# Zero-padded queries: one full-row score matmul for both maps of differential attention

**Profiler page.** One profiled execution on the slowest core, in us unless ns is written; L12 is line 12 of the kernel. 1 busy time (PEld: TensorE's weight loads), 2 busy tenths in 40 slices (PEclk: granted clock), 3 DMA queues, 4 the chain that ended last, 5 costly groups with the idle time before them and its releaser, 6 DMA issues.

```text
span 3875.4 us, 90510 instructions; the slowest of 8 cores (3855.0 to 3875.4 us)
## 1 busy us (share of the span) xinstructions
PE 3738.9 (96%) x34254; PEld 2091.6 (54%) x34254; DVE 1414.8 (37%) x3498; ACT 2348.0 (61%) x2753; POOL 493.2 (13%) x455
## 2 busy tenths in 40 slices
PE   6999999999999999999999999999999979999997
PEld 2444444566666666666666666666444434444443
DVE  3455554322232332222323233223555534333333
ACT  1222222899999999999999999998111121222211
POOL 0000000000000000000000000000222214333335
PEclk7899999999999999999999999999999989999999
DMA  8999999420102002011020020000122153222221
GB/s 248 164 141 163 157 151 117 80 71 16 61 18 82 18 17 71 18 39 49 17 72 17 17 72 6 28 7 17 55 77 87 49 161 115 78 77 77 99 81 72
DMA packets 228724, 286.77 MB, mean 74 GB/s; under 512 B 109347, under 2 KB 187683, under 8 KB 222156
## 3 DMA queue, kind: packets, MB, share of 16 engines
q1 hardware_dynamic: 220304, 263.22, 30.9%
q10 hardware_dynamic: 7996, 17.75, 1.5%
HBM read 196.78 MB, written 84.16 MB: 72 GB/s over the span
## 4 chain that ended last, share of the span: by engine, by line
PE 89%; DVE 3%; DMA 3%; issue 2%; POOL 2%; ACT 1%; DVEq 0%; POOLq 0%; SPq 0%; ACTq 0%
PE ps L225 88%; POOL wX L239 1%; PE ps L228 1%; ACT PB L236 1%; DMA wX<-w_gate 1%; DMA ksb<-w_ada 1%; DMA uo<-w_ada 0%; DMA wX<-x_own 0%; DVE PB L239 0%; DMA out<-wX 0%; DVE wX L244 0%; DVE wX L247 0%; DVE TX L243 0%; DMA stgA<-w_in 0%; DVE XO L247 0%
## 5 line engine op out<-in xcount | busy, mean ns | idle before, releaser
L236 ACT ACTIVATE PB<-ps 128x1024 bf16<-128x1024 f32 (+1 forms) x2176 | 1964.3, 1066 | 35.2 <-PE ps L225 16.7
L225 PE MATMUL ps<-VT,PB 128*128 128x129 bf16 x16896 | 1351.0, 221 | 20.4 <-DVE PB L239 20.1
L225 PEld LDWEIGHTS ps<-VT,PB 128*128 128x128 bf16 x16896 | 971.3, 97 | 466.2 <-issue 452.7
L225 PE MATMUL ps<-QT,KT 64*128 64x256 bf16 x8704 | 844.0, 268 | 22.4 <-ACT PB L236 3.3
L225 PE MATMUL ps<-uTc,wX 128*128 128x512 bf16 x2560 | 559.1, 379 | 0.0
L239 DVE TENSOR_TENSOR PB<-PB,TPb 128x768 bf16<-128x768 bf16 (+2 forms) x376 | 144.4, 406 | 1015.0 <-ACT PB L236 1014.9
L225 PEld LDWEIGHTS ps<-QT,KT 64*128 64x128 bf16 x8704 | 295.6, 93 | 267.0 <-issue 60.0
L225 PEld LDWEIGHTS ps<-uTc,wX 128*128 128x128 bf16 x2560 | 250.2, 98 | 300.1
L239 POOL TENSOR_TENSOR MQ<-MQ,mhalf 128x2 f32<-128x2 f32 x128 | 90.8, 709 | 1951.9 <-DVE MQ L247 1951.9
L225 PE MATMUL ps<-uT,wk 128*128 128x512 bf16 x1024 | 236.9, 391 | 8.9 <-DVE uT L244 6.4
L225 PE MATMUL ps<-wv,uT 128*128 128x512 bf16 x1024 | 231.9, 388 | 6.2 <-DVE wv L250 4.4
(11 more groups left out here) (119 smaller groups left out, 2736.6 us busy)
## 6 DMA issues: line engine op xcount, KB each, us to landing
xt<-x_kv SPq DMA_DIRECT2D x16, 2048.0 KB, 17.5
stgW<-w_in SPq DMA_DIRECT2D x20, 1024.0 KB, 5.6
v_scr<-vsb SPq DMA_DIRECT2D x64, 260.0 KB, 17.8
VT<-v_scr SPq DMA_DIRECT2D x32, 520.0 KB, 9.5
kT_scr<-ksb SPq DMA_DIRECT2D x16, 1024.0 KB, 14.5
KT<-kT_scr SPq DMA_DIRECT2D x32, 512.0 KB, 9.1
uTc<-uT_scr SPq DMA_DIRECT2D x16, 1024.0 KB, 7.0
wX<-x_own ACTq DMA_DIRECT2D x32, 512.0 KB, 3.9
```

What stands on the lines that cost most here:

```text
L225: return lambda e: e.matmul(out, lhsT, rhs, start=start, stop=stop)
L236: return lambda e: e.activation(out, in_, func, **kw)
```

**Timings so far.**

| what | before |
| --- | --- |
| median of 3 runs (us) | 3873.69 (3868.68 to 3876.06) |
| profiled execution: time, span (us) | 3876.91, 3875.4 |
| TensorE (PE) matmul busy (us) | 3738.9, 96% |
| TensorE weight load (PEld) busy (us) | 2091.6, 54% |
| ScalarE (ACT) busy (us) | 2348.0, 61% |
| VectorE (DVE) busy (us) | 1414.8, 37% |
| exponentials (2176): busy (us), mean of one (ns) | 1964.3, 1066 |
| value matmuls (16896): busy (us), mean of one (ns) | 1351.0, 221 |
| score matmuls (8704): busy (us), mean of one (ns) | 844.0, 268 |

**Task.**

```python
# D_MODEL 1024, BATCH 4, SEQ 8192, 8 heads, head_dim d = 64, two q/k maps, values of 2d = 128
u = layer_norm(x) * (1 + scale) + shift
q, k, v, z_a, bg, cg, xin, z_c = split(u @ w_in)
# diff_attention, per head, causal, T5 bias shared by both maps:
s = einsum('bhiqd,bhikd->bhiqk', q * d**-0.5, k) + bias      # i = 0, 1: the two maps
p = softmax(where(causal, s, -1e30), axis=-1)
a = p[:, :, 0] - lam * p[:, :, 1]
o = einsum('bhqk,bhkd->bhqd', a, v)
# then RMS norm of o, gates, a gated convolution branch, output projection, post-norm
```

**Modification.** The query tile gets a second axis for the map. In the part for the first map the rows 64 to 127 are zero, in that for the second the rows 0 to 63; so one matmul over all 128 rows of a key block gives the scores of both maps, 512 columns side by side, and a unit has two score matmuls instead of four. Bank a of the score pair now holds key block a with both maps (before: map m with both key blocks), which makes the exponential's output contiguous. The padded tile is as large as the two query tiles together, is held once, and is reloaded by quarters for the next head while the present one still runs; the first head's order of strips is changed for that.

```diff
--- before.py
+++ after.py
@@ -359,7 +359,7 @@
         bgate = sp_("bgate", [128, 16])
         ccol = sp_("ccol", [128, 8])
 
-        QORD = [0, 11, 1, 10, 2, 9, 3, 15, 4, 14, 5, 13, 6, 12, 7, 8]
+        QORD = [0, 11, 1, 10, 15, 2, 14, 3, 13, 9, 12, 8, 4, 7, 5, 6]
         UORD = [x_ for y_ in range(8) for x_ in (15 - y_, y_)]
 
 
@@ -519,12 +519,17 @@
                          reads=mk_, writes=bk(*b) + [("uT", s, dmc)],
                          scale=scale1[:, dmc:dmc + 1], bias=modc[:, dmc:dmc + 1])
 
-            KT, VT, QT = [None, None], [None, None], [None, None]
+            KT, VT, QZ = [None, None], [None, None], [None]
+
+            def load_q(h, pc):
+                for m in range(2):
+                    rows = slice(64 * m, 64 * m + 64)
+                    sc.dma("sp", QZ[0][rows, 4 * pc:4 * pc + 4, m, :],
+                           qT_scr[h][rows, pc * 1024:(pc + 1) * 1024].rearrange("p (j x) -> p j x", j=4),
+                           reads=[("qT_scr", 2 * pc), ("qT_scr", 2 * pc + 1)], writes=[("QZ", pc, m)])
 
             def load_piece(h, pc):
                 hs = h % 2
-                sc.dma("sp", QT[hs][:, pc * 1024:(pc + 1) * 1024], qT_scr[h][:, pc * 1024:(pc + 1) * 1024],
-                       reads=[("qT_scr", 2 * pc), ("qT_scr", 2 * pc + 1)], writes=[("QT", hs, pc)])
                 sc.dma("sp", KT[hs][:, pc * 2048:(pc + 1) * 2048], kT_scr[h][:, pc * 2048:(pc + 1) * 2048],
                        reads=[("kT_scr", t) for t in range(4 * pc, 4 * pc + 4)], writes=[("KT", hs, pc)])
                 sc.dma("sp", VT[hs][:, pc * 16:(pc + 1) * 16, :], v_scr[h][:, pc * 16:(pc + 1) * 16, :],
@@ -644,16 +649,19 @@
         with mem.scope() as sbb:
             KT[0] = sbb("KT0", [128, S], BF16)
             VT[0] = sbb("VT0", [128, 64, 130], BF16)
-            QT[0] = sbb("QT0", [128, 4096], BF16)
+            QZ[0] = sbb("QZ", [128, 16, 2, 256], BF16)
             NPB = 7
             PB = [sbb(f"PB{i}", [128, 2, 2, 256], BF16) for i in range(NPB)]
-            for fam_, old_ in (("KT", ("xt",)), ("VT", ("xt", "stgA")), ("QT", ("stgA",))):
+            for fam_, old_ in (("KT", ("xt",)), ("VT", ("xt", "stgA")), ("QZ", ("stgA", "xn"))):
                 assert sc.alias[fam_] == set(old_), (fam_, sc.alias[fam_])
+            for m in range(2):
+                sc.add("dve", MSET(QZ[0][64 * m:64 * m + 64, :, 1 - m, :], 0.0), writes=[("QZ9", m)])
             for pc in range(3):
+                load_q(0, pc)
                 load_piece(0, pc)
             a_last(15)
+            load_q(0, 3)
             load_piece(0, 3)
-            QT[1] = sbb("QT1", [128, 4096], BF16)
             KT[1] = sbb("KT1", [128, S], BF16)
             VT[1] = sbb("VT1", [128, 64, 130], BF16)
             NE = 4
@@ -685,14 +693,12 @@
                 s = n % 2
                 hs = h % 2
                 c0 = 128 if u == 2 * jj + 1 else 0
-                qs = slice(jj * 256 + c0, (jj + 1) * 256)
                 for a in range(2):
                     kb = 2 * u + a
-                    for m in range(2):
-                        rows = slice(64 * m, 64 * m + 64)
-                        sc.add("pe", MM(PS[s][:, m * 512 + a * 256 + c0:m * 512 + a * 256 + 256],
-                                        KT[hs][rows, kb * 128:(kb + 1) * 128], QT[hs][rows, qs]),
-                               reads=[("KT", hs, kb // 16), ("QT", hs, jj // 4)], writes=bk(s, m))
+                    sc.add("pe", MM(PS[s][:, a * 512:(a + 1) * 512].rearrange("p (m x) -> p m x", m=2)[:, :, c0:256],
+                                    KT[hs][:, kb * 128:(kb + 1) * 128], QZ[0][:, jj, :, c0:256]),
+                           reads=[("KT", hs, kb // 16), ("QZ", jj // 4, 0), ("QZ", jj // 4, 1), ("QZ9", 0), ("QZ9", 1)],
+                           writes=bk(s, a))
 
             def stage2(n):
                 h, jj, u, st = units[n]
@@ -700,12 +706,22 @@
                 if jj == 14 and u == 4 and h + 1 < 8:
                     for pc in range(4):
                         load_piece(h + 1, pc)
+                if h + 1 < 8 and (jj, u) == ((8, 2) if h == 0 else (10, 2)):
+                    load_q(h + 1, 3)
+                    load_q(h + 1, 0)
+                if h > 0 and jj == 15 and u == 6:
+                    load_q(h, 2)
+                    load_q(h, 1)
                 p = n % NPB
                 pk = [("PB", p)]
                 c0 = 128 if u == 2 * jj + 1 else 0
-                src = PS[s][:].rearrange("p (m a x) -> p m a x", m=2, a=2)
-                dst = PB[p][:].rearrange("p a m x -> p m a x")
-                sc.add("act", ACTV(dst[:, :, :, c0:256], src[:, :, :, c0:256], AF.Exp), reads=[], writes=bk(s) + pk)
+                src = PS[s][:].rearrange("p (a m x) -> p a m x", m=2, a=2)
+                if c0 == 0:
+                    sc.add("act", ACTV(PB[p][:].rearrange("p a m x -> p (a m x)"), PS[s][:], AF.Exp), reads=[],
+                           writes=bk(s) + pk)
+                else:
+                    sc.add("act", ACTV(PB[p][:, :, :, c0:256], src[:, :, :, c0:256], AF.Exp), reads=[],
+                           writes=bk(s) + pk)
                 tk = ["TPb", "TPb0", "TPb3"]
                 if u == 2 * jj - 1:
                     tab = bass.AP(TPb, h * 256 + 128, [[2048, 128], [0, 2], [1, 64]])
```

**After the run.** Run time went up by 2.9%.

The kernel became slower: ratio 1.029 of the time after to the time before, 95% interval 1.021 to 1.037. The profiled execution took 3972.56 us, its slowest core 3970.1 us (before: 3876.91 and 3875.4). The median over all executions after, 4249.88 us, has some in it in which the cores of one die ran at a lower granted clock; the ratio leaves those out, and both profiles here are undisturbed (granted clock 0.988 to 0.990 over the cores after).

A forecast was written before the change was run, and what follows sets the result against it. The prediction took ScalarE's 0.917 us a unit to bound attention, with TensorE just under at 0.89 to 0.90. Half of at most 37 us saved, side work zero, gave 3858 us, range 3828 to 3894.

The forecast's parts named there:

- ScalarE's 0.917 us: Attention: exponentials on ScalarE bound each unit at about 0.917 us, before the change.
- TensorE's sum of 0.43 + 0.46 = 0.89 to 0.90 us: Attention unit after the change: two score matmuls 0.43 us, eight value matmuls 0.46, provided weight-change stalls vanish; under ScalarE's 0.917.
- 0.39 us with the pipeline's latency in it: Attention before the change: four 64-row score matmuls of 256 columns, overlapping, streamed in about 0.39 us.
- 546 exponentials in 500 us: Attention before the change: the exponential count read as 0.916 us a unit.
- The 0.92 us that the prediction read at a strip's end: Attention, strip's end: an exponential with scores ready at 914.68 ended at 916.09, 0.92 us after its predecessor; sign that ScalarE bounds.
- The prediction's case for a slower kernel: Attention: TensorE becomes last engine; stalls or exposed weight loads cost 0.01 us a unit, some 20 us: 3895 us; slower chance 0.27.
- half of 37 us: Attention: contiguous exponential write saves ScalarE at most 0.017 us x 2176 units = 37 us; half counted on.
- The side work: Padding clears, quarter reloads and new strip order: claimed off the path, counted as zero.

**Why the prediction was wrong.**

**The main cause.** Attention works in units of two key blocks by 256 queries. The kernel keeps two pairs of PSUM banks for their scores, and each pair goes round in a turn: TensorE writes the scores of a unit, ScalarE takes their exponential, and only then can TensorE write scores there again. Before the change four 64-row score matmuls overlapped in pairs and took 0.43 us from the first weight load to the last result; two full-row matmuls of 512 columns one after the other take 0.62. The turn grew from 1.71 us (without the time in which exponentials queued at ScalarE) to 1.91. Half of it, 0.955 us a unit, is above the 0.917 us that ScalarE needs, so this ring of hand-offs became the limit. In the profiled executions attention grew by 88.5 us on the slowest core, from 1998.1 to 2086.5. Of these, 59 lie between successive full-width exponentials (0.961 us apart on average, 0.930 before). The other 29 lie where a full exponential follows the half-width one that ends a strip of queries: there the turn of 1.91 less the 0.49 us of the half-width one leaves 1.42, and the median gap measured is 1.42, against 1.17 before. With a third pair of score banks the changed kernel took 0.9937 (0.9892 to 0.9983) of the time before the change, instead of 1.029; with four of the eight value matmuls pushed between the two score matmuls, and no work added, it took 1.0807.

**The step that failed.** The prediction held ScalarE's 0.917 us against TensorE's sum of 0.43 + 0.46 = 0.89 to 0.90 us and concluded that TensorE "hardly moves, and stays just under". Both numbers hold: with three pairs of score banks, ScalarE's queued exponentials end 0.917 us apart, and where TensorE doesn't wait its score blocks follow each other in 0.89, also after the change. But the larger of two engines' sums was the pace here only with enough banks between them. The prediction summed work and left out latency: the 0.2 us that the loss of overlap adds to one turn. It even set 0.39 us with the pipeline's latency in it beside 0.43 without; measured alike, from first weight load to last result, they are 0.43 and 0.62. The wait that it had no term for is that of TensorE for the bank pair.

**ScalarE's limit was read rightly, its slack not at all.** Before the change the exponentials did queue (1368 of them ended 0.916 to 0.919 us behind the one ahead). That 546 exponentials in 500 us make 0.916 as well is partly chance: this average mixes full ones 0.930 us apart, half-width ones at 0.49 and the full ones behind those at 1.17. The 0.92 us that the prediction read at a strip's end is the better sign. The ring's slack was 0.917 - 0.855 = 0.06 us a unit (0.855 is half of 1.71), 0.12 us a turn, and the change took 0.2. The prediction's case for a slower kernel named TensorE as the last engine and 0.01 us a unit; the direction was right, the mechanism and the size were not.

**The contiguous write** was to save half of 37 us, the whole of the predicted gain. (Half of 37 would give 3855 us, not the 3858 that was written; nothing hangs on it.) Put alone into the old kernel it changed the time by a ratio of 0.9999 (0.9973 to 1.0024). Full exponentials that don't queue take 1.02 us with either write.

**The side work was not free.** The prediction counted the clearing of the padding, the reloads and the new strip order as zero. For the last two no cost shows: with a third pair of score banks in both, attention took 1956 us with the change and 1963 without. The clearing is another matter. In the trace of the changed kernel VectorE runs two clears of 3.47 us in the last projection tile, ahead of the copies that TensorE's next matmuls need (timeline, last column idle time and what ended it):

```profile
648.05 3.47 DVE L253 MEMSET QZ<- 64x4096 bf16 x1 [0.79 <-PE ps L228]
...
652.41 3.47 DVE L253 MEMSET QZ<- 64x4096 bf16 x1 [0.89 <-issue]
...
656.60 1.01 PE L225 MATMUL ps<-uT,wk 128*128 128x512 bf16 x2 [8.36 <-DVE uT L244]
```

TensorE stood still for 8.36 us there, and then ran nine matmuls in 4.00 us, which take about 2 us at full clock; by this estimate 10 us were lost. Attention began 11 us later than before (699.0 against 687.9). It did so in all three profiled kernels that clear the padding (699 to 705 us, medians of the cores) and in none of the three that don't (687 to 691). No run moved the clears alone, so that they are the cause of the 11 us is read from the traces, not tested.

**Overlap and busy share.** The Trainium skill, "TensorE: Matmul & The Clock Gate", section "Part 3: Packing small matmuls — row/col tiling", says that small matmuls placed on different tiles of the array can run at the same time. The traces agree: four 64x256 matmuls of the old kernel took 0.40 us, and two 128x512 ones of the changed kernel, with as many columns in all, 0.59. The Trainium skill, "Perfetto Trace Analysis", section "Identifying the Most-Contended Engine", warns that the matmul busy share is not a good measure of how close a kernel is to the roofline. In this case it said little: 96% before and 94% after, while the time rose by 2.9% and TensorE's wait for the banks had become part of the limit.

**What to carry to other kernels.**

Where two engines hand buffers to each other, work out two rates: each engine's own time per unit, and the length of one full turn (both engines' latencies and both hand-offs) divided by the number of buffers; the largest set the pace in this kernel, with two bank pairs and with three. A change that keeps an engine's work but lengthens one block of it, such as giving up concurrent matmuls, spends slack of the turn; look first whether the consumer's instructions queue, by whether they start before the one ahead ends and last longer for it.

**What the runs showed of the hardware.**

A ScalarE instruction's span holds time in which it stands behind its predecessor: in these runs the same 1024-column exponential is shown with 1.02 us when ScalarE is free and with 1.37 us on average where three pairs let it queue, at an unchanged rate of 0.917. Its mean is a gauge of how full the queue is, not of its cost.

TensorE's waits in the ring hardly appear as idle time, because a matmul's modelled end lies behind its stream. In the timeline of the kernel after the change two 512-column matmuls start 0.21 us apart and each is shown with 0.38; eight value matmuls from 1501.32 end at 1501.94 while the next score load is already at 1501.77. In the stretch from 1400 to 1900 us the waits view gives TensorE 14 us of waits, although 522 units of 0.89 us would fill at most 465 of the 500 us. The chain that ended last puts 82% of the span on matmuls.

After the 8.36 us standstill the granted clock of the stretch from 656 to 662 us was 0.62, and nine 512-column matmuls took 4.00 us, 0.44 us each: the lower of the two levels, 1.2 GHz, for most of it; from 662 us on it was 1.00 again. Before the change, with no standstill, it was 1.00 throughout.
